# First block of a hybrid encoder layer: the first x tile and the first weight matrix through another DMA queue as float32, with the cast on the engines

## The diff under test

The first x tile and `wu` are read by SyncE's queue, without a cast, into two float32 buffers `x0f` and `wuf`, in the same four pieces. ScalarE copies each piece of `x0f` into the bfloat16 tile before it makes the squares, and TensorE and the squares wait for these copies by the new semaphore `s_x0`. VectorE's scaling of `wu`, which was in place, now reads `wuf` and writes `wu`. GpSimd's queue begins with tile 1, once the third piece of tile 0 has landed. SyncE issues the parameters and `cst` once `wz` has landed, no longer once `wu` has. The new buffers use the room of buffers that are written later.

```diff
+        with ExitStack() as first:
+            x0f = sbt(nc, first, "x0f", [128, 8, 512], F32)
+            wuf = sbt(nc, first, "wuf", [128, 8, 512], F32)
...
+        s_x0 = c.sem("u_x0")
...
         def wait_x(e, s):
             if s == 0:
-                for p in range(4):
-                    d_x0[p].wait(e, 0)
+                e.wait_ge(s_x0, 4)
...
         def sp_prog(q):
             P.d_npre.start(q.dma_start(out=P.npre[:], in_=dr["npre"]))
             for p in range(4):
-                d_wu[p].wait(e, 0)
+                d_x0[p].start(q.dma_start(out=x0f[:, 2 * p:2 * p + 2, :], in_=xsrc(0)[:, 2 * p:2 * p + 2, :]))
+                d_wu[p].start(q.dma_start(out=wuf[:, 2 * p:2 * p + 2, :], in_=dr["wu"][:, 2 * p:2 * p + 2, :]))
+            d_wz.wait(e, 0)
             for d in range(2):
                 d_par[d].start(q.dma_start(out=par[d][:], in_=dr["ssm_par"][d]))
             P.d_cst.start(q.dma_start(out=cst[:], in_=dr["cst"]))
...
         def pool_prog(q):
             e = c.pool.on(q)
-            for p in range(4):
-                d_x0[p].start(q.dma_start(out=xb[0][:, 2 * p:2 * p + 2, :], in_=xsrc(0)[:, 2 * p:2 * p + 2, :]))
-                d_wu[p].start(q.dma_start(out=wu[:, 2 * p:2 * p + 2, :], in_=dr["wu"][:, 2 * p:2 * p + 2, :]))
-                if p == 0:
-                    e.settle(q.memset(ones[:], 1.0 / D))
-                    e.settle(q.memset(epst[:], EPS))
-                    q.memset(npi[:], -PI).then_inc(s_set, 1)
+            e.settle(q.memset(ones[:], 1.0 / D))
+            e.settle(q.memset(epst[:], EPS))
+            q.memset(npi[:], -PI).then_inc(s_set, 1)
+            d_x0[2].wait(e, 0)
             P.d_x[1].start(q.dma_start(out=xb[1][:], in_=xsrc(1)))
             d_wz.start(q.dma_start(out=wz[:], in_=dr["wz"]))
...
         def act_prog(q):
             e = c.act.on(q)
+            for p in range(4):
+                d_x0[p].wait(e, 0)
+                q.activation(out=xb[0][:, 2 * p:2 * p + 2, :], in_=x0f[:, 2 * p:2 * p + 2, :], func=AF.Copy).then_inc(s_x0, 1)
             squares(e, q, 0)
...
                     for kt in range(8):
-                        d_x0[kt // 2].wait(e, 0)
+                        e.wait_ge(s_x0, kt // 2 + 1)
                         e.wait_ge(s_wu, kt + 1)
...
                 d_wu[kt // 2].wait(e, 0)
-                q.tensor_scalar(out=wu[:, kt, :], in0=wu[:, kt, :], scalar1=P.npre[:, kt:kt + 1], scalar2=None,
+                q.tensor_scalar(out=wu[:, kt, :], in0=wuf[:, kt, :], scalar1=P.npre[:, kt:kt + 1], scalar2=None,
                                 op0=ALU.mult).then_inc(s_wu, 1)
```

## The computation

```python
for i in range(DEPTH):                       # DEPTH = 1
    hn = rms_norm(h, norm_pre[i])            # (4, 8192, 1024)
    proj = hn @ w_in[i]
    u_s, z_s, q, k, v, z_n = jnp.split(proj, splits, axis=-1)   # 512 columns each
    y_s = s5_bidirectional(u_s, ssm_a_re[i], ssm_a_im[i], ssm_log_dt[i],
                           ssm_b_re[i], ssm_b_im[i], ssm_c_re[i], ssm_c_im[i], ssm_d[i])
    y_s = jax.nn.gelu(y_s.astype(hn.dtype))
    y_s = y_s * jax.nn.sigmoid(y_s @ w_glu[i] + b_glu[i])
    y_s = y_s * jax.nn.silu(z_s)
    y_n = neighborhood_attention_2d(q, k, v, na_rpb[i]) * jax.nn.silu(z_n)
    mix = jnp.concatenate([y_s, y_n], axis=-1) @ w_out[i]
    h = h + rms_norm(mix, norm_post[i])
    e = rms_norm(p[i] @ w_ple[i], ple_norm[i])
    h = h + jax.nn.sigmoid(h @ w_ple_gate[i]) * e
```

## Baseline

| | |
|---|---|
| time, median of 3 runs | 1182.23 us (1181.22 to 1184.38) |
| the profiled execution: time | 1184.92 us |
| the profiled execution: span of the slowest core | 1183.4 us (all cores: 1167.2 to 1183.4) |
| granted TensorE clock, mean of a core | 0.933 to 0.943 |
| busy share of the span: TensorE, VectorE, ScalarE, GpSimd | 85%, 74%, 54%, 15% |
| DMA queues' share of 16 engines: SyncE's (hardware), GpSimd's (software) | 40.7%, 23.2% |

### Profiler output for the unedited kernel

How to read it: one execution, slowest core, us unless ns; L and a number is a source line. 1 busy time by engine, 2 the same in 40 slices (tenths; PEclk the granted TensorE clock), 3 DMA queues, 4 the chain that set the end, 5 groups by cost and what they waited for, 6 DMA issues and landing times.

```text
span 1183.4 us, 21222 instructions; the slowest of 8 cores (1167.2 to 1183.4 us)
## 1 busy us (share of the span) xinstructions
PE 1001.9 (85%) x6480; PEld 494.0 (42%) x6480; DVE 875.9 (74%) x1363; ACT 638.1 (54%) x1020; POOL 173.2 (15%) x233
## 2 busy tenths in 40 slices
PE   4778889963798898998989886777758999999995
PEld 1233334421364454554545443434423444444442
DVE  0287889746777878878788454878865899999974
ACT  1435343401354445544554647999974666666552
POOL 2000000001000000000000000000001455555554
PEclk9889999986899999999999895989978999999999
DMA  9976897988515344453444368787574677777663
GB/s 127 216 139 125 178 197 157 182 181 165 154 39 155 116 117 126 126 155 95 112 124 147 101 214 258 175 224 176 130 161 107 156 176 159 198 194 162 168 143 125
DMA packets 122590, 182.22 MB, mean 154 GB/s; under 512 B 51696, under 2 KB 92656, under 8 KB 118512
## 3 DMA queue, kind: packets, MB, share of 16 engines
q1 hardware_dynamic: 113904, 136.43, 40.7%
q0 software_dynamic: 8576, 44.44, 23.2%
HBM read 153.69 MB, written 61.08 MB: 181 GB/s over the span
## 4 chain that ended last, share of the span: by engine, by line
PE 35%; DVE 22%; issue 9%; DMA 5%; ACT 4%; DVEq 1%; SPq 1%; POOL 0%; POOLq 0%; ACTq 0%
PE ps L1678 9%; PE ps L1711 8%; PE ps L1426 4%; PE ps L1395 3%; PE ps L917 3%; DVE sb_R L1112 3%; DVE sb_tt L1098 3%; PE ps L1690 2%; DMA sb_Ub<-u_d 2%; DVE sb_MM L1061 2%; ACT sb_E L1369 2%; PE ps L1701 2%; DVE sb_x L1050 2%; DVE sb_tt L1122 2%; DVE sb_tm L1144 2%
## 5 line engine op out<-in xcount | busy, mean ns | idle before, releaser
L407 PE MATMUL ps<-sb_x,sb_wu 128*128 128x512 bf16 x480 | 110.2, 388 | 15.9 <-DVE sb_ust L442 13.8
L1711 PE MATMUL ps<-sb_wgate,sb_h1T 128*128 128x512 bf16 x512 | 115.7, 379 | 4.4 <-ACT sb_sg L1653 4.4
L1369 ACT ACTIVATE sb_E<-ps 128x1024 bf16<-128x1024 f32 (+5 forms) x144 | 107.3, 809 | 3.8 <-PE ps L1395 3.3
L1456 DVE TENSOR_TENSOR sb_E<-sb_E,sb_x 128x1024 bf16<-128x1024 bf16 (+3 forms) x128 | 71.3, 592 | 38.9 <-ACT sb_E L1369 38.3
L917 PE MATMUL ps<-sb_x,sb_wk 128*128 128x512 bf16 x288 | 74.9, 407 | 14.7 <-PEq L602 12.2
L1395 PE MATMUL ps<-sb_Qb,sb_Kb 64*128 64x256 bf16 (+3 forms) x544 | 52.3, 265 | 40.7 <-ACT sb_E L1369 37.0
L1605 POOL TENSOR_TENSOR sb_et<-sb_et,sb_h 128x1024 f32<-128x1024 f32 x32 | 75.4, 2357 | 63.7 <-DVE sb_h L1741 57.4
L1426 PE MATMUL ps<-sb_E,sb_Vb 128*64 128x256 bf16 (+4 forms) x1088 | 81.0, 268 | 2.3 <-issue 1.0
L407 PEld LDWEIGHTS ps<-sb_x,sb_wu 128*128 128x128 bf16 x480 | 47.4, 100 | 77.5 <-issue 25.1
L1648 ACT ACTIVATE sb_h1b<-sb_h 128x1024 bf16<-128x1024 f32 x32 | 33.8, 1057 | 80.8 <-DVE sb_h L1741 80.8
L1711 PEld LDWEIGHTS ps<-sb_wgate,sb_h1T 128*128 128x128 bf16 x512 | 50.0, 98 | 65.3 <-issue 5.4
(11 more groups left out here) (201 smaller groups left out, 2026.8 us busy)
## 6 DMA issues: line engine op xcount, KB each, us to landing
sb_xo<-xo SPq DMA_DIRECT2D x32, 512.0 KB, 5.0
out<-sb_et SPq DMA_DIRECT2D x32, 512.0 KB, 5.3
sb_x<-xs POOLq DMA_DIRECT2D x15, 1024.0 KB, 12.0
sb_x<-xn POOLq DMA_DIRECT2D x9, 1024.0 KB, 8.4
u_d<-sb_ust SPq DMA_DIRECT2D x128, 64.0 KB, 4.4
sb_Ub<-u_d SPq DMA_DIRECT2D x32, 256.0 KB, 4.9
v_d<-sb_Vs SPq DMA_DIRECT2D x9, 768.0 KB, 6.9
sb_Vb<-v_d SPq DMA_DIRECT2D x9, 768.0 KB, 6.9
```

Of the source, the lines that this page charges most:

```text
L407: ins = q.matmul(B.pair(k)[:, (ct % 2) * 512:(ct % 2) * 512 + 512], lhsT=w[:, kt, ct * 128:(ct + 1) * 128], rhs=x[:, kt, :], start=(kt == ...
L1369: B.emptied(k, q.activation(out=E[n % NE][:, 0:2 * m].rearrange("p (h m) -> p h m", h=2), in_=B.pair(k).rearrange("p (h m) -> p h m", h=2) ...
L1456: q.tensor_tensor(out=ev, in0=ev, in1=tv, op=ALU.mult).then_inc(s_prob, 1)
L1711: ins = q.matmul(B.pair(k)[:, 512 * h:512 * h + 512], lhsT=h1T[t % 2][:, kt, :], rhs=X.wgate[:, kt, 512 * h:512 * h + 512], start=(kt == 0 ...
```

## Measured

New time over old: 1.0067, so slower.

| | time, median | ratio to before |
|---|---|---|
| before, in the runs beside the change | 1185.08 us | |
| after | 1191.4 us | 1.0067 (95% interval 1.0044 to 1.009) |

0.67% of 1185.08 us is 7.9 us, with the interval 5.2 to 10.7. The profiled execution after took 1191.34 us; its slowest core is core 4.

The account below looks back on a forecast made before the run. Transfers were taken to bound the first 57 us; later constants add about 5 us to 1182.2, less what ScalarE and VectorE find ready, giving 1186 us, range 1177 to 1194.

Parts of the forecast that it names:

- The bound at the start: First 57 us: bound by transfers; landings of `wz` (41.74), the parameters' second half (48.74) and the constants (56.76) gate the block.
- The early start: Start of the kernel: uncast pieces on SyncE's queue bring the last piece of `wu` at 16 to 19 us, not 24.48.
- `wz` and the parameters: First block: `wz` lands near 32 to 34 us, the parameters' second half at about 57; 5 to 8 us gained are lost.
- The constants: First block: VectorE's constants land at 62 to 64 us, some 5 us later than before.
- The shift stays: After 80 us: TensorE is busy 36.01 of 40 us, so a shift of VectorE's start is hardly made good later.
- The size: Whole kernel: about +5 us on 1182.2, less what ScalarE and VectorE find ready; 1186 us predicted.
- the deduction for what ScalarE and VectorE would find ready: Whole kernel: an amount without its own figure, taken off the +5 us for work these engines find ready.
- The strongest way to the other side: First block: parameters load in 20 us instead of 32, constants land near 52, early start kept: 1177 us; faster 0.27.

## Looking back

### Why the prediction was right, and where its terms were off

The main cause: SyncE issued the parameters only when `wz` had landed, no longer when `wu` had. In the traces the parameters take some 24 us from issue to landing wherever they stand (24.3 us before, 25.4 in the changed kernel with SyncE's wait put back, 23.8 and 24.2 us in the two kernels with them behind `wz`), and two engines stand until they are there: ScalarE, and VectorE behind it. The kernel before with this one wait changed, and nothing else, took 1.0059 of its time (1.0039 to 1.008), 7 us of the change's 7.9. The changed kernel with this one wait put back took 1.0005 (0.9982 to 1.0029).

**The bound at the start.** The prediction said that transfers bound the first 57 us and that three landings gate the first block: `wz`, the second half of the parameters (ScalarE), and the constants (VectorE). The traces bear it out. The DMA share was 1.00 or more in each of the stretches 9 to 24, 24 to 41 and 41 to 57 us before, and in the changed kernel VectorE sat idle 23.65 us, until 58.94 us, behind ScalarE, which had waited for the parameters until 57.31.

**The early start.** The prediction had the last piece of `wu` at 16 to 19 us; in the slowest core it came at 20.39, and at 20.3 in the mean of the cores, where the kernel before had 22.4. This gain was forecast too large. The prediction took it that uncast pieces skip the late first landing, and the first landing of `wu` hardly moved: 9.12 us after, 9.38 before, and its transfer took 7.0 us from issue to landing in both kernels. The DMA engines were as full as before (share 1.03 and 1.07), and the 295 GB/s instead of 138 were mostly the same elements at twice the width. The Trainium skill, "DMA: Bandwidth & Descriptors", in its Specifications, gives a first-byte latency of about 0.6 us for SyncE's path and about 1 us for GpSimd's; these two landings show no such difference: the transfers took the same 7.0 us, and the 0.26 us between them come from an earlier issue (2.00 us after, 2.31 before).

**`wz` and the parameters.** The prediction put `wz` at 32 to 34 us, the second half of the parameters at about 57, and so the gain at `wz` lost there. Measured: 33.10 us and 57.31 us. That `wz` came out right is in part luck: tile 1 and `wz` were issued from 14.66 us on, where the forecast time less its 15 us for these 4 MB puts the issue at 17 to 19 us, and they took 18.4 us. By the prediction's own figures the gain at `wz` was 7.7 to 9.7 us, not the 5 to 8 that it names; nothing else in its sum hangs on this. Little of the gain at `wz` is the float32 path's: in the mean of the cores `wz` was ready at 38.9 us before, 37.9 with the float32 path alone, 34.5 with the parameters alone moved, and 33.0 with both. What `wz` gained, it gained mostly because the parameters were out of its way, and TensorE could not use it: its banks were full until ScalarE let VectorE evict tile 1, and it idled 16.21 us before the second half of the products with `wz` (60.31 us), where before it had idled 2.90:

```profile
51.74 5.30 PE L407 MATMUL ps<-sb_x,sb_wz 128*128 128x512 bf16 x16 [2.90 <-DVE sb_ust L442]
```

**The constants.** The prediction had them at 62 to 64 us, as what VectorE waits for last. They landed at 60.2 us, while VectorE was evicting tile 1, and the parameters, by way of ScalarE, were what ended last. The start of VectorE's parameter work at 61.21 us (61.3 in the mean) was nonetheless near what was forecast: 4.5 us later than before in the slowest cores, 6.0 in the mean, against the 5 forecast. Both waits matter. With ScalarE's moved one tile back, VectorE evicted tile 1 at 37.01 us and then stood 24.17 us for the constants, and the time was 1.0106 (1.0081 to 1.0131) of before.

**The shift stays.** The prediction said that a shift of VectorE's start would hardly be made good, since TensorE was busy 36.01 of 40 us behind it. The shift does stay. Over six kernels whose start of the parameter work lies between -2.3 and +10.4 us of that before, the mean span of the eight cores moved from -1.4 to +9.6 us in the profiled executions and from +1.1 to +12.1 over all executions: 11.0 us for 12.7 both times, so about nine tenths of a shift reach the end. The reason given is not borne out: after the change TensorE was busy only 32.38 of 40 us in 80 to 120 us, so it had room, and the shift stayed. Which engine keeps it there was not tested.

**The size.** The forecast of 1186 us stood for some 4 us more than the 1182.2 us known then. The measured change is 7.9 us with an interval of 5.2 to 10.7, about twice as much. The start of the parameter work alone, +6.0 us in the mean, is more than the forecast, and the deduction for what ScalarE and VectorE would find ready did not show. That 1191.4 us is within the range up to 1194 is owed to the width of the range.

**The strongest way to the other side.** It was that the parameters, with `wz` and tile 1 out of their way, load in 20 us instead of 32, so that the constants land near 52 us. They took 26.2 us instead of 31.0, and the parameters did not gain at all. Tiles 2 and 3, which come behind `wz` in the same queue, took the place of `wz` beside them: while the parameters loaded, GpSimd's queue had 68.7% of the DMA engines' time and SyncE's 30.7% (33 to 57 us), where before it was 71.4% and 29.3% (24 to 49 us).

**What the placement would need.** The changed kernel with the 96 columns that the engines wait for, and then the constants, ahead of the rest of the parameters, all still behind `wz`, began the parameter work at 55.9 us in the mean, where the changed kernel has 61.3 and the kernel before 55.2. Its mean span over all executions was 2.9 us above that of before (1.3 to 4.5), against 6.4 for the change as it was, so about half of the loss came back. Its timed ratio, 1.0041 with an interval of 1.0005 to 1.0076, is too wide to confirm this.

**What stays open.** Two kernels ended later than the start of their parameter work tells. With SyncE's wait put back, so that the float32 path stands alone, that work began 2.3 us earlier, and the mean span over all executions was 1.1 us longer (-0.1 to +2.3), the time 1.0005. With the small part of the parameters first it began 0.7 us later, and the mean span was 2.9 us longer. These are 3.4 and 2.2 us beyond the start, where the changed kernel has 0.4 and the kernel before with the one wait changed 0.1. What they are is not known. The traces do not show them in the first block: in the profiled execution of the float32 path alone the gain was 3.1 us at 270 us and 2.4 us at 766 us.

### What to carry to other kernels

When loads are reordered, ask for each one not how much room it gives to the others but which engine stands until it lands, and what that engine holds up meanwhile. Here a load of `wz` that came 8.6 us earlier was worth nothing, since a 24 us transfer that two engines wait for had been put behind it. The start of the work that all later tiles stand behind, here VectorE's parameter work, told the change of the mean span to within 0.1 to 3.4 us, better than any of the earlier landings. And where a few us are at stake, compare many executions: in two kernels the profiled execution alone would have shown 2.5 and 2.9 us less than the mean of all.

### What the runs showed of the hardware

In a stretch in which the DMA engines are full and most of their time goes to GpSimd's queue, the size of a transfer of SyncE's queue hardly told when it would land: two of 48 KB took 11.8 and 17.8 us, one of 485.5 KB 19.5 us, two of 1024 KB 22.0 and 23.8 us, issued one behind the other within 3 us (core 0, with 69.5% of the engines' time on GpSimd's queue and 30.0% on SyncE's). For comparison, whole loads of 512 KB landed 5.0 us after their issue in the median over the kernel before. The Trainium skill, "DMA: Bandwidth & Descriptors", in "Queues, rings and completion order", says that each DMA engine takes turns between the queues it has work for and drains a whole packet from one before it switches. By that rule a small transfer would wait its turns behind the packets of the other queue, and the 11.8 us for 48 KB agree with it; no run here varied the packets of the other queue. Nor was it tested whether the short rows matter: the 48 KB are 128 rows of 384 bytes, the 1024 KB 128 rows of 8192. A load cast to bfloat16 on GpSimd's queue and the same load uncast on SyncE's took the same 7.0 us for the first piece of `wu`.
